# Two-phase MLPs on Trainium2: all up tiles, then all down products, both as seven half-size products, with the activations in DRAM between

## The chip, the cores and the metric

The kernel runs on one core of a Trainium2 chip. The metric is the device time of one launch in microseconds, as a median over runs; the profile is one further execution, recorded instruction by instruction.

The core has a matrix engine (TensorE, PE in the profile, with its weight loads as PEld), VectorE (DVE), ScalarE (ACT), GpSimd (POOL) and a queue processor that issues transfers (SyncE, SP). They run side by side and meet at semaphores only. Matmul results land in eight banks of PSUM; everything else lives in SBUF, 128 partitions wide.

## The reference

Two layers (a gated linear attention layer, then a sliding-window attention layer) run over 1024 prompt tokens and 64 sample tokens that share their weights, 1088 columns in the kernel. Each layer ends with an MLP, and only the MLPs are changed:

```python
D_MODEL, D_FF = 1024, 4096

def squared_relu_mlp(h, w_up, w_down):
    return jnp.square(jax.nn.relu(h @ w_up)) @ w_down

# in trunk, for each layer i, behind its mixer:
    x = x + rms_norm(o, norm_g[i, 1])
    h = rms_norm(x, norm_g[i, 2])
    x = x + rms_norm(squared_relu_mlp(h, mlp_w_up[i], mlp_w_down[i]), norm_g[i, 3])
```

## The kernel before

Activations lie features first: 8 tiles of 128 features by T = 1088 columns. Every float32 product is made of three matmuls on rounded operands: each operand is split into a high part (`hi`, a rounded copy, made by ScalarE) and a low part (`lo`, the difference of the two, made by VectorE for activations and by GpSimd for weights), and hi x hi, hi x lo and lo x hi are summed in PSUM. A weight *unit* is 128 x 1024 numbers (512 KB); units stream from DRAM through four slots (`w_raw`, whose place `w_lo` later takes, and `w_hi`).

An MLP has 32 up tiles (128 hidden features each) in 8 groups of four (`FF_GROUPS`, `FF_TILES`). A group is worked up and then down at once:

- Group 0 shares its time with the norm of the stage before (a `Border`): a first wave of 4 tiles x 3 column blocks (384, 384 and 320 columns), with the norm's work on all engines in between; `keep` is the norm's factor by column. Then `first_down`, plain.
- Groups 1 to 6 (`PAIRED`) stand in a loop: four up tiles as plain products (`dense_set`: 8 k x 3 passes x 3 blocks = 72 matmuls a tile), then `paired_down`: for each of four pairs p of output tiles, seven products of half size (the scheme of Strassen and Winograd: 2 x 2 blocks of the weights by 2 x 2 blocks of the activations, 7 products in place of 8). A product takes 2 tiles kappa x 3 passes x 2 halves of 272 columns. The sums of blocks that it needs are made on the way: of activations by VectorE (`add`), of weights by VectorE (`mix`: three subtractions, from the pair's unit into a second slot). VectorE adds each product from its bank to `y` (`take_product`, line 1402); the basis of `y` is turned once before and once after (`change_basis`).
- Group 7 goes up plainly and down in the order in which the next norm wants the result (`end_part`).

Activations never leave SBUF. ScalarE squares and rounds (`square`, `high`, `high_pair`), VectorE takes up tiles (`take_up`, line 1367) and makes the low parts (`low`, line 1390), GpSimd makes the weights' low parts (line 219 for plain units, line 266 for a pair: 768 and 1024 columns). The order on each engine is written out by hand; a bank is given back by a semaphore that TensorE waits for (`slot_free`), and SP loads a unit when the slot's last matmul is reported (`load_groups`).

## Time and profile before

| what | value |
|---|---|
| median of three runs | 2476.63 us (2475.12 to 2477.98) |
| the profiled execution's own time | 2476.98 us |
| its span, first to last instruction | 2475.2 us |
| TensorE busy | 2419.3 us, 98% |
| VectorE, ScalarE, GpSimd busy | 50%, 38%, 25% |
| mean granted TensorE clock | 0.992 |
| DRAM traffic | 117.74 MB read, 19.40 MB written |

The span is cut into instructions; the profile gives their start and duration, what they waited for, and the chain of work that ended last, followed back from the end. A line number is that of the kernel before, and can be a helper's. A matmul's duration in the profile overlaps its neighbours', so that the pace is read from runs of matmuls in the chain and not from single ones. The kernel's four stages follow one another: the first mixer, the first MLP, the second mixer, the second MLP, with a norm's work laid over each border.

### The profile page before, as it was taken

Reading aid. Unit: us, or ns where it says so; the run is one execution under the profiler, and the core shown is the slowest. Engines: PE = TensorE matmul, PEld = TensorE weight load, DVE = VectorE, ACT = ScalarE, POOL = GpSimd, SP = SyncE. Lnnn points to the kernel's source line nnn. Section 1 sums busy time; section 2 is a strip of 40 time slices with the busy share of each in tenths; the row PEclk is TensorE's granted clock in tenths of the full one; section 3 lists DMA queues with packets and bytes.
Section 4 is the critical chain, followed back from the end, with each engine's and each line's share of the span. In section 5 each row is a group of like instructions: output and inputs, shape, how many; then the busy total and the mean of one; then the engine's idle time right before and its main releaser. Section 6 shows DMA issues by size and latency. Waiting matters only on the chain.

```text
span 2475.2 us, 45129 instructions
## 1 busy us (share of the span) xinstructions
PE 2419.3 (98%) x18094; PEld 2289.4 (92%) x18094; DVE 1240.9 (50%) x2325; ACT 935.3 (38%) x1826; POOL 626.4 (25%) x352
## 2 busy tenths in 40 slices
PE   8999999999999999999999999999999999999998
PEld 8888887799999999999999877699999999999997
DVE  6554455418245545545548344516435455445546
ACT  5454544527222232232226455536412322322222
POOL 0101020116213223322326101014313223233233
PEclk9999999999999999999999999899999999999999
DMA  3101011015111011111115100014211111111024
GB/s 113 44 18 51 19 42 41 22 47 167 60 35 60 31 45 59 42 34 59 51 47 161 62 27 19 31 35 135 75 43 44 34 59 51 34 51 59 26 80 132
DMA packets 62725, 139.03 MB, mean 56 GB/s; under 512 B 8544, under 2 KB 39520, under 8 KB 62592
## 3 DMA queue, kind: packets, MB, share of 16 engines
q1 hardware_dynamic: 54720, 130.51, 16.3%
q10 hardware_dynamic: 7808, 6.56, 0.9%
q8 instruction: 94, 1.54, 0.3%
q14 instruction: 39, 0.32, 0.0%
q0 software_dynamic: 64, 0.10, 0.0%
HBM read 117.74 MB, written 19.40 MB: 55 GB/s over the span
## 4 chain that ended last, share of the span: by engine, by line
PE 88%; DVE 6%; ACT 3%; issue 2%; ACTq 0%; POOL 0%; DVEq 0%; POOLq 0%
PE banks L326 32%; PE banks L310 22%; PE banks L1176 20%; PE banks L2242 4%; PE banks L2377 1%; PE banks L2396 1%; DVE y L753 1%; DVE norm_acc_x L713 1%; PE banks L1752 1%; PE banks L1733 1%; PE banks L1720 1%; PE banks L1760 1%; ACT banks L625 1%; PE banks L2386 1%; DVE norm_acc L702 1%
## 5 line engine op out<-in xcount | busy, mean ns | idle before, releaser
L219 POOL TENSOR_TENSOR w_lo<-w_raw,w_hi 128x1024 fp32r<-128x1024 f32 x116 | 285.5, 2466 | 1036.4 <-ACT w_hi L214 1036.0
L310 PE MATMUL banks<-h_hi,w_hi 128*128 128x384 f32 (+1 forms) x1224 | 423.3, 346 | 4.7 <-DVE h_lo L2807 2.1
L310 PE MATMUL banks<-h_lo,w_hi 128*128 128x384 f32 (+1 forms) x1224 | 404.6, 331 | 0.0
L310 PE MATMUL banks<-h_hi,w_lo 128*128 128x384 f32 (+1 forms) x1224 | 404.2, 330 | 0.0
L266 POOL TENSOR_TENSOR w_lo<-w_raw,w_hi 128x768 fp32r<-128x768 f32 x96 | 202.4, 2129 | 638.9 <-DVE w_raw L252 638.9
L1402 DVE TENSOR_TENSOR y<-banks,y 128x544 f32<-128x544 f32 x336 | 243.3, 724 | 201.8 <-PE banks L1176 197.4
L326 PE MATMUL banks<-h_hi,w_hi 128*128 128x384 f32 (+1 forms) x1368 | 301.9, 329 | 2.0 <-DVE y L1402 2.0
L326 PE MATMUL banks<-h_lo,w_hi 128*128 128x384 f32 (+1 forms) x1368 | 301.3, 328 | 0.0
L326 PE MATMUL banks<-h_hi,w_lo 128*128 128x384 f32 (+1 forms) x1368 | 301.3, 328 | 0.0
L310 PEld LDWEIGHTS banks<-h_hi,w_hi 128*128 128x128 f32 x1224 | 232.0, 190 | 27.3 <-issue 19.3
L326 PEld LDWEIGHTS banks<-h_hi,w_hi 128*128 128x128 f32 x1368 | 233.5, 188 | 2.4 <-issue 2.4
L326 PEld LDWEIGHTS banks<-h_hi,w_lo 128*128 128x128 f32 x1368 | 233.8, 188 | 0.0
L326 PEld LDWEIGHTS banks<-h_lo,w_hi 128*128 128x128 f32 x1368 | 233.7, 188 | 0.0
L310 PEld LDWEIGHTS banks<-h_lo,w_hi 128*128 128x128 f32 x1224 | 232.5, 190 | 1.3
L310 PEld LDWEIGHTS banks<-h_hi,w_lo 128*128 128x128 f32 x1224 | 231.7, 189 | 0.0
L214 ACT CAST w_hi<-w_raw 128x1024 fp32r<-128x1024 f32 x132 | 137.9, 1046 | 189.7 <-DMA w_raw<-in_units 188.8
L1176 PE MATMUL banks<-mlp_a_hi,w_hi 128*128 128x272 f32 x768 | 158.5, 288 | 0.0
L1176 PE MATMUL banks<-mlp_a_lo,w_hi 128*128 128x272 f32 x768 | 158.4, 288 | 0.0
L1176 PE MATMUL banks<-mlp_a_hi,w_lo 128*128 128x272 f32 x768 | 158.2, 288 | 0.0
L1367 DVE SCALAR_TENSOR_TENSOR mlp_a_raw<-banks,keep 128x768 f32<-128x768 f32 (+1 forms) x60 | 40.7, 720 | 209.1 <-PE banks L326 209.1
L2884 DVE COPY_PREDICATED gla_att<-gla_masks,banks 128x128 f32<-128x128 uint8 (+1 forms) x108 | 31.8, 295 | 176.5 <-PE banks L2362 174.1
L1176 PEld LDWEIGHTS banks<-mlp_a_lo,w_hi 128*128 128x128 f32 x768 | 120.3, 189 | 0.0
(238 smaller groups left out, 4481.9 us busy)
## 6 DMA issues: line engine op xcount, KB each, us to landing
w_raw<-in_units SPq DMA_DIRECT2D x180, 512.0 KB, 3.5
x_scratch<-y SPq DMA_DIRECT2D x48, 192.0 KB, 2.6
norm_x<-x_scratch SPq DMA_DIRECT2D x28, 192.0 KB, 3.3
x_scratch<-y SPq DMA_DIRECT2D x24, 160.0 KB, 1.8
norm_x<-x_scratch SPq DMA_DIRECT2D x20, 160.0 KB, 2.9
y<-in_x SPq DMA_DIRECT2D x16, 192.0 KB, 4.9
out_y<-y SPq DMA_DIRECT2D x16, 192.0 KB, 3.3
norm_x<-in_x SPq DMA_DIRECT2D x12, 192.0 KB, 3.2
```

Of the source, the lines that this page charges most:

```text
L214: self.chip.nc.scalar.copy(self.chip.w_hi[:, s], self.chip.w_raw[:, s]).then_inc(self.hi_done, 1)
L219: c.nc.gpsimd.tensor_tensor(c.w_lo[:, s], c.w_raw[:, s], c.w_hi[:, s].bitcast(F32), ALU.subtract).then_inc(self.ready, 1)
L266: c.nc.gpsimd.tensor_tensor(c.w_lo[:, s, at], c.w_raw[:, s, at], c.w_hi[:, s, at].bitcast(F32), ALU.subtract).then_inc(self.pair_ready, 1)
L310: mm = chip.nc.tensor.matmul(out, w, x, start=(first and n == 0), stop=(last and n == 2))
L326: mm = chip.nc.tensor.matmul(chip.banks[:, bank0 + b, 0:WIDTH[b]], w, x[:, k, COLS[b]], start=(k == 0 and n == 0), stop=(k == n_k - 1 and ...
L625: nc.scalar.activation(out, y, ACT.Square).then_inc(self.s.squared_x, 1)
L702: self.chip.nc.vector.tensor_tensor(acc, before, square, ALU.add).then_inc(self.s.summed, 1)
L1176: mm = nc.tensor.matmul(chip.banks[:, bank + c, 0:half], w, x[:, c * half:(c + 1) * half], start=(not prod.adds and kappa == 0 and n == 0) ...
L1367: op = nc.vector.scalar_tensor_tensor(out=out, in0=bank, scalar=0.0, in1=keep, op0=ALU.max, op1=ALU.mult)
L1402: nc.vector.tensor_tensor(y, self.slot_banks(self.PRODUCTS[i].slot), y, ALU.add).then_inc(self.prod_added, 1)
L2242: mm = nc.tensor.matmul(out, x, y, start=(k == 0 and i == 0), stop=(k == KT - 1 and i == 2))
L2884: nc.vector.copy_predicated(a, self.masks[0:n, i, 0:n], chip.banks[0:n, self.X_BANK, i * P:i * P + n]).then_inc(self.att_step if i < 2 els ...
```

## The change

An MLP now runs in two phases. The first wave (4 tiles) stays. Then all other up tiles follow: two plain ones, whose time covers the making of the operands, and 13 *doubles* (`DOUBLES`) of two up tiles each, in seven half-size products over 4 pairs of k (7 x 4 x 6 = 168 matmuls of 272 columns). The sums of the activations' blocks (`sums_of_h`, from ScalarE's scaled copies `gain`) are made once for an MLP. A double's four result blocks are combined by VectorE from the banks (`double_until_c21`), with one copy by ScalarE, squared by ScalarE, and summed for the way down (`sums_of_act`); SP stores all seven blocks to DRAM (`store_set`, 1.95 MB). Up weights use four pairs of slots, two of them in the place of `y`, which is free at that time; VectorE does their `mix`.

Going down, 7 groups (`GROUPS`) of four hidden tiles are worked in 4 units each (28 units d, 7 x 2 x 6 = 84 matmuls of 272 columns). The seven operand blocks of the next group come back from DRAM in seven pieces (`load_piece`, 557 KB each), are rounded by ScalarE (`high_piece`), and their low parts are made by VectorE (`low_piece`, 1088 columns). Here GpSimd does the weights' `mix`, ahead of their low parts. The four tiles of the first wave go down last, plainly, in the norm's order. The three-pass products, the norms and the mixers are unchanged. The core of the diff (removed code, counters of semaphores and layout left out):

```diff
-FF_GROUPS = 8
-FF_TILES = 4
+FF_TILES = 32
+FIRST_TILES, PLAIN_TILES = 4, 2
+SETS = (FF_TILES - FIRST_TILES) // 2
+DOUBLES = SETS - 1
+GROUPS = SETS // 2
...
+    def mix(self, engine, ops, unit):
...
+        ops.tensor_tensor(two(to[:, 0:2 * QUARTER]), of(raw, 0)[:, None, :].to_broadcast([P, 2, QUARTER]),
+                          two(raw[:, QUARTER:3 * QUARTER]), ALU.subtract).then_inc(self.mixed, 1)
+        engine.wait_ge(self.mixed, n + 1)
+        ops.tensor_tensor(of(to, 2), of(raw, 2), of(to, 0), ALU.subtract).then_inc(self.mixed, 1)
+        engine.wait_ge(self.mixed, n + 2)
+        ops.tensor_tensor(of(to, 3), of(to, 2), of(raw, 3), ALU.subtract).then_inc(self.mixed, 1)
...
+    PRODUCTS = (Product(1, 0, False), Product(5, 1, False), Product(4, 2, False), Product(3, 0, True),
+                Product(2, 1, True), Product(6, 3, False), Product(7, 2, True))
...
     def tensor(self, pe):
...
+        def double_bank(n, i, first=False):
...
+            before, k = {0: (1, self.C11_TAKEN), 1: (1, self.C12_RAW), 2: (1, self.C21_RAW), 4: (0, self.C22_TWO),
+                         5: (1, self.C22_FULL), 6: (0, self.C22_THREE)}[i]
+            pe.wait_ge(self.stepped, self.step(n + -before, k))
...
+        def down_bank(d, i):
+            before, n = {0: (1, 4), 1: (1, 5), 2: (1, 7), 3: (0, 1), 4: (0, 2), 5: (1, 6), 6: (0, 3)}[i]
+            pe.wait_ge(self.y_added, self.adds(d + -before, n))
...
+        double(0, 0, first=True)
+        with pe.Fori(1, (DOUBLES + 1) // 2) as r:
+            double(2 * r + -1, 1)
+            double(2 * r, 0)
+        down(0, 0, first=True)
+        with pe.Fori(1, (GROUPS + 1) // 2) as r:
+            down(2 * r + -1, 1)
+            down(2 * r, 0)
...
     def sync(self, sp):
+        for n in range(1, DOUBLES - 1):
+            sp.wait_ge(self.prod_full, self.double_count(n - 1, 4))
+            for part in range(2):
+                ws.load_pair(sp, self.double_unit(n + 1, part))
+            store_set(n)
...
     def scalar(self, act):
+                a = self.first_act[:, j, COLS[b]]
                 nc.scalar.activation(a, a, ACT.Square).then_inc(self.first_squared, 1)
                 self.before.scalar_in_first_wave(act, b, j)
+                if b == NB - 1:
+                    gain(j)
+                    if j in (1, 2):
+                        ws.high(act, u0 + FIRST_TILES + j - 1)
...
     def vector(self, dve):
+        def sums_of_h(k):
...
+            dve.wait_ge(self.gained, self.gains(3 * k + 3))
+            nc.vector.scalar_tensor_tensor(out=self.s3_raw[:, k], in0=x21, scalar=gain, in1=of(self.S2), op0=ALU.mult,
+                                           op1=ALU.subtract).then_inc(self.stepped, 1)
...
                 self.before.vector_in_first_wave(dve, b, j)
+                if b == NB - 1:
+                    sums_of_h(j)
+        for part in range(2):
+            ws.mix(dve, nc.vector, self.double_unit(0, part))
+        for k in range(KT // 2):
+            r = self.row(k)
+            low(self.s_lo[:, r], self.s_raw[:, r], self.s_hi[:, r], self.operands(k + 1))
+        take_plain(0)
...
+        take_plain(1)
+        sums_of_act(0, self.squares(PLAIN_TILES))
+        for n in range(DOUBLES):
+            double_until_c21(n)
+            if n < DOUBLES - 1:
+                sums_of_act(n + 1, self.double_squares(n, 4))
+
+        for d in range(PAIRS * GROUPS):
+            g, p = divmod(d, PAIRS)
+            for i in range(self.N_PROD):
+                take_product(d, i)
+                if d == 0 and i < 3:
+                    low_piece(0, 4 + i)
+                if g < GROUPS - 1:
+                    piece = {(1, 2): 0, (1, 5): 1, (2, 1): 2, (2, 3): 3, (2, 5): 4, (3, 2): 5, (3, 5): 6}.get((p, i))
+                    if piece is not None:
+                        low_piece(g + 1, piece)
+                elif p in (1, 2) and i in (2, 5):
+                    low_first(2 * (p - 1) + (i == 5))
+            if d == 0:
+                sums_of_act(DOUBLES, self.double_squares(DOUBLES - 1, 4))
+            if g == GROUPS - 1:
+                turn_back(p)
...
     def gpsimd(self, pool):
+        for n in range(DOUBLES):
+            for part in range(2):
+                ws.low_pair(pool, self.double_unit(n, part))
+        for d in range(PAIRS * GROUPS):
+            if d == 0:
+                pool.wait_ge(self.prod_full, self.double_count(DOUBLES - 2, 6))
+            elif d == 1:
+                pool.wait_ge(self.prod_full, self.double_count(DOUBLES - 1, 6))
+            else:
+                pool.wait_ge(self.prod_full, self.down_count(d - 2, 6))
+            ws.mix(pool, ops, self.down_unit(d))
+            ws.low_pair(pool, self.down_unit(d))
```

A double's VectorE order is: combine products 0 to 2 into C22 (two adds, steps C22_TWO and C22_THREE), `mix` the next double's first weight pair, take a11, `mix` the second pair, then after product 5 complete C22, make and take a12 and a22, after product 6 make and take a21 (steps C12_RAW, C21_RAW).

## Rows read from the trace of the kernel before

**Rows 1.** The page, part 1: busy time, share of the span, instructions.
```profile
PE 2419.3 (98%) x18094; PEld 2289.4 (92%) x18094; DVE 1240.9 (50%) x2325; ACT 935.3 (38%) x1826; POOL 626.4 (25%) x352
```
**Rows 2.** Chain of waits in the first MLP's loop: start, us, what.
```profile
743.85 41.94 PE banks L1176 x336
785.78 48.00 PE banks L326 x288
```
**Rows 3.** Chain of waits, end of the first MLP's first wave.
```profile
624.07 10.57 PE banks L310 x72
634.63 0.63 issue
```
**Rows 4.** Stretches of 5 us, second MLP's first wave: busy by engine, clock, DMA.
```profile
1750.00:1755.00 5.00, 3.60 (x23) 3.28 (x22) 3.51 (x7) 3.81 (x9) 1.41 (x2) 0.98 0.19 66
1755.00:1760.00 5.00, 5.00 (x25) 4.97 (x25) 2.04 (x7) 1.66 (x4) 0.00 (x0) 0.68 0.02 3
```
**Rows 5.** Groups by form on VectorE: busy us, mean ns of one, idle before.
```profile
L1402 DVE TENSOR_TENSOR y<-banks,y 128x544 f32<-128x544 f32 x336 | 243.3, 724 | 201.8 <-PE banks L1176 197.4
L1390 DVE TENSOR_TENSOR mlp_a_lo<-mlp_a_raw,mlp_a_hi 128x544 fp32r<-128x544 f32 x72 | 51.8, 720 | 0.4
L247 DVE TENSOR_TENSOR w_raw<-w_raw 128x512 f32<-128x512 f32 x48 | 32.7, 682 | 0.0
L250 DVE TENSOR_TENSOR w_raw<-w_raw 128x256 f32<-128x256 f32 x48 | 20.4, 425 | 1.7
L1453 DVE TENSOR_TENSOR mlp_a_lo<-mlp_a_raw,mlp_a_hi 128x1088 fp32r<-128x1088 f32 x6 | 7.8, 1292 | 13.9 <-ACT mlp_a_hi L1324 13.9
```
**Rows 6.** Groups by form on ScalarE.
```profile
L1292 ACT CAST mlp_a_hi<-mlp_a_raw 128x544 fp32r<-128x544 f32 x72 | 46.6, 647 | 2.1
L257 ACT CAST w_hi<-w_raw 128x768 fp32r<-128x768 f32 x48 | 40.0, 834 | 153.2 <-DMA w_raw<-in_units 152.8
L259 ACT CAST w_hi<-w_raw 128x1024 fp32r<-128x1024 f32 x48 | 50.6, 1055 | 96.4 <-DVE w_raw L252 96.4
L1324 ACT CAST mlp_a_hi<-mlp_a_raw 128x1088 fp32r<-128x1088 f32 x6 | 6.6, 1104 | 0.2
L614 ACT ACTIVATE norm_sq<-y,gains 128x384 f32<-128x384 f32 x28 | 17.0, 607 | 1.4 <-POOL y L768 1.1
L616 ACT CAST h_hi<-norm_sq 128x384 fp32r<-128x384 f32 x28 | 14.4, 514 | 0.9
```
**Rows 7.** Groups by form on GpSimd.
```profile
L266 POOL TENSOR_TENSOR w_lo<-w_raw,w_hi 128x1024 fp32r<-128x1024 f32 x48 | 115.5, 2406 | 0.0
L266 POOL TENSOR_TENSOR w_lo<-w_raw,w_hi 128x768 fp32r<-128x768 f32 x48 | 88.9, 1853 | 638.9 <-DVE w_raw L252 638.9
L768 POOL TENSOR_TENSOR y<-y,mlp_s_raw 128x384 f32<-128x384 f32 x8 | 7.9, 1006 | 5.7 <-DVE y L753 5.7
```
**Rows 8.** Timeline of VectorE: start us, us, instruction, count, idle before it.
```profile
576.95 1.41 DVE L274 TENSOR_TENSOR w_lo<-w_raw,w_hi 128x1024 fp32r<-128x1024 f32 x1
...
624.56 0.49 DVE L1354 SCALAR_TENSOR_TENSOR mlp_a_raw<-banks,keep 128x320 f32<-128x320 f32 x1 [1.36 <-ACT keep L648]
...
695.95 1.35 DVE L1367 SCALAR_TENSOR_TENSOR mlp_late_t_raw<-banks,keep 128x768 f32<-128x768 f32 x2 [5.92 <-PE banks L326]
...
751.48 0.72 DVE L1402 TENSOR_TENSOR y<-banks,y 128x544 f32<-128x544 f32 x1 [0.77 <-PE banks L1176]
...
1241.01 3.50 DVE L1453 TENSOR_TENSOR mlp_a_lo<-mlp_late_t_raw,mlp_a_hi 128x1088 fp32r<-128x1088 f32 x1
```
**Rows 9.** Timeline of GpSimd.
```profile
576.25 2.99 POOL L768 TENSOR_TENSOR y<-y,norm_x 128x384 f32<-128x384 f32 x2 [3.71 <-DVE y L753]
...
749.40 4.21 POOL L266 TENSOR_TENSOR w_lo<-w_raw,w_hi 128x768 fp32r<-128x768 f32 x2 [18.91 <-DVE w_raw L252]
...
1238.71 8.07 POOL L219 TENSOR_TENSOR w_lo<-w_raw,w_hi 128x1024 fp32r<-128x1024 f32 x2 [5.79 <-ACT w_hi L214]
```
**Rows 10.** The page, part 6: DMA issues, KB each, median us to landing.
```profile
w_raw<-in_units SPq DMA_DIRECT2D x180, 512.0 KB, 3.5
```

More of the change, by code:

```diff
@@ L1104, in tensor @@
         for b in range(NB):
[L1105 to L1106 removed]
+            for j in range(FIRST_TILES):
+                n = FIRST_TILES * b + j
                 if b == 0:
@@ L1199, in paired_down, with product @@
-        def paired_down(g):
+        for j in range(PLAIN_TILES):
+            ws.wait_ready(pe, u0 + FIRST_TILES + j)
+            if j == 0:
+                pe.wait_ge(self.first_taken, self.firsts(self.FIRSTS - 1))
+            else:
+                self.before.keep_ready(pe, NB - 1)
+            for k in range(KT):
+                mm = dense_set(chip, self.PLAIN_BANKS[j], k, KT, k * P, j, chip.h_hi, chip.h_lo)
+            mm.then_inc(self.prod_full, 1)
+            ws.finish()
+        def product(i, operands, weights):
+            prod, half = self.PRODUCTS[i], HALF_T // 2
+            bank = self.SLOT_BANKS[prod.slot]
+            for n_k, (k, (place, n)) in enumerate(zip(operands, weights)):
+                at = prod.block % 4 * QUARTER + n * P
+                w_hi, w_lo = (w[:, prod.block // 4, at:at + P] for w in ws.tiles(place)[:2])
+                x_hi, x_lo = self.operand(i, k, chip.h_hi, self.s_hi), self.operand(i, k, chip.h_lo, self.s_lo)
+                last = n_k == len(operands) - 1
+                for m, (w, x) in enumerate(((w_hi, x_hi), (w_hi, x_lo), (w_lo, x_hi))):
+                    for c in range(2):
+                        mm = nc.tensor.matmul(chip.banks[:, bank + c, 0:half], w, x[:, c * half:(c + 1) * half],
+                                              start=(not prod.adds and n_k == 0 and m == 0), stop=(last and m == 2),
+                                              skip_group_check=True)
+                        if m == 0 and c == 0:
+                            ws.tell_used(mm)
+                yield n_k
+            mm.then_inc(self.prod_full, 1)
@@ L1232, in end_part @@
+                    if p == 0:
+                        pe.wait_ge(self.a_ready, self.piece_count(g, i))
+                    for _ in product(i, operands, weights):
+                        pass
+        double(0, 0, first=True)
[6 more added lines that the diff above has]
+            down(2 * r, 0)
         def end_part(b, m, k):
-            if b == 0 and k == 0 and m % 2 == 0:
-                ws.wait_ready(pe, u0 + 8 * last + FF_TILES + m // 2)
@@ new lines, in scalar @@
+        for k in range(KT // 2):
+            act.wait_ge(self.stepped, self.steps(4 * k + 4))
+            nc.scalar.copy(self.s_hi[:, self.row(k)], self.s_raw[:, self.row(k)]).then_inc(self.a_hi_done, 1)
+        for part in range(2):
+            ws.high_pair(act, self.double_unit(0, part))
+        act.wait_ge(self.stepped, self.steps(self.PLAIN_STEP + 1))
+        tiles = [self.act[:, 2 * j:2 * j + 2] for j in range(PLAIN_TILES)]
+        square(tiles[0])
+        act.wait_ge(self.prod_full, self.plains(PLAIN_TILES))
@@ new lines, in combine, with relu @@
+        def combine(n, k, out, left, right, op, before=None):
+            if before:
+                dve.wait_ge(self.stepped, self.step(n, before))
+            nc.vector.tensor_tensor(self.halves(out), left, right, op).then_inc(self.stepped, 1)
+        def relu(n, out, source, half, before):
+            dve.wait_ge(self.stepped, self.step(n, before))
+            nc.vector.scalar_tensor_tensor(out=out, in0=source, scalar=0.0, in1=keep[half], op0=ALU.max,
+                                           op1=ALU.mult).then_inc(self.stepped, 1)
```

883 lines of the change are left out of this document (462 added, 421 removed).

## The prediction

> **What bounds the kernel now.** I read the page first: TensorE is busy for 98% of the span [rows 1], so the questions are how many matmul columns remain and what new gaps open. Next the chain of waits inside an MLP: it is TensorE alone, 48.00 us for four up tiles (288 matmuls of 384, 384 and 320 columns) and then 41.94 us for one group's products (336 matmuls of 272 columns), without a gap [rows 2]. That is 166.7 ns and 124.8 ns a matmul, in both shapes 0.46 ns a column: a half-size product pays nothing extra, and saved columns are saved time as long as nobody makes TensorE wait. Last I read the MLP's first stretch, where other engines decide: the last block's tiles take 3.52 us each, then 0.63 us of issue [rows 3], and before them a gap of 1.4 us (the second MLP's shown: 3.60 us busy of 5) after which the granted clock was at the lower of its two levels, 1.2 and 2.4 GHz, for some 3.2 of the next 5 us (mean 0.68) [rows 4].
>
> **The gain: fewer columns.** Per MLP the kernel before issues 2304 + 576 = 2880 wide matmuls (up; groups 0 and 7 down) and 6 x 4 x 7 x 2 x 6 = 2016 narrow ones. After: 288 + 144 + 288 = 720 wide (first wave, two plain tiles, end) and 13 x 7 x 4 x 6 + 28 x 7 x 2 x 6 = 4536 narrow. So 2160 x 0.1667 = 360.0 us go and 2520 x 0.1248 = 314.6 us come: 45.4 us less per MLP, 90.8 us in all. TensorE's pace becomes 21.0 us for a pair of up tiles and 10.5 us for one unit of down products.
>
> **The price: engines that must keep that pace.** My prices, from the groups of instructions: VectorE on 544 columns 0.72 us, with a PSUM source or without, on 1088 columns 1.29, so 1.05 ns a column plus 0.15 (1632 columns: 1.86); `mix` 0.68 + 2 x 0.425 = 1.53 [rows 5]. ScalarE 0.65 on 544, 1.10 on 1088, 0.83 and 1.06 on the two halves of a weight pair; a scaled copy costs 0.09 more than a cast of the same size, so 0.74 on 544 [rows 6]. GpSimd 1.85 on 768 and 2.41 on 1024 columns, 2.16 ns a column plus 0.19, which also gives the 1.01 of 384 [rows 7]. `mix` on GpSimd shows in no row: by that line 1.30 + 2 x 0.74 = 2.8 us, with its two own waits some 3.2. Bounds: the 1.53 of VectorE below, twice the line (5.6) above.
>
> What decides is that VectorE and GpSimd exclude each other. A VectorE `w_lo` issued at 576.95 took 1.41 us, ending 1.1 us after GpSimd's running add would have ended (576.25 + 1.01); GpSimd's next add then waited for it, 2.99 us for two [rows 8, 9]. At 1241.01 a 1.29 us difference took 3.50, and two GpSimd differences worth 4.8 took 8.07. But a VectorE add with a PSUM source at 751.48, in the middle of GpSimd's work of 749.40 to 753.61, took its usual 0.72 [rows 8, 9]. So an instruction that reads two SBUF operands waits for GpSimd's whole running instruction, and the other way round. The kernel before hardly collides; the new one does so in each stretch.
>
> *Start of an MLP.* In the last block the new `gain` and `sums_of_h` stand between one tile's take and the next: 0.49 + 0.5 (square) + 3 x 0.74 + 4 x 0.72, with waits 6.15 us a tile against TensorE's 3.52. The first take is at 624.56 [rows 8]; the third, which frees the banks for the plain tiles, comes two rounds and one collision (2.4 us with unit 4's difference) later, at 639.8, where TensorE is free at 634.6: 5 us. Behind it VectorE's queue goes on: four rounds 24.6, collisions 4.8, two `mix` 3.1, four differences of 1632 columns 7.4, two collisions with pair differences 4.25, one plain take 1.35 [rows 8], which is 624.6 + 45.5 = 670.1. TensorE is ready at 634.6 + 24.0 = 658.6. In all 11.5 us, and 0.5 more on S3's operands: 12. Without a collision 2.5, with two more 15.
>
> *Up, 12 more doubles.* In 21.0 us VectorE has 5 combines and 4 relus of 0.72, 4 sums and two `mix`: 12.4 us; ScalarE about 7; GpSimd 8.5. In order: first `mix` from 9.8 to 11.4 us, GpSimd's pair to 15.8 (the second `mix` gets in between: 17.4), second pair to about 21.8. Its last half is wanted 4.5 us into the next double, at 25.5. The sums end 7.4 us into the next double, and only combine C22_TWO waits, wanted at 12. The 1.95 MB that `store_set` writes must be out before a11 is taken again; 512 KB land in 3.5 us [rows 10], so four times that is about 14 us, and the take may slip to 20 before TensorE's next product 0 misses it. Behind `store_set` in SP's queue stand only weights that are wanted 15 us later. Zero, then, hidden under products 2 to 6; if that cover is gone, 1 us a double or 13 an MLP.
>
> *Up to down.* `low_piece` 4, 5, 6, the first takes and `sums_of_act` share VectorE's queue while GpSimd mixes. Product 2 waits 0.6 for C21_RAW; products 5 and 6 wait 1 and 2 for pieces that are 1.29 us each and blocked by pair differences; product 3 of the second unit waits for a take behind four sums, which alternate with three mix steps and a difference: 4 x 0.72 + 2.8 + 1.85 = 7.5 us, 3.5 of it uncovered. 7 us; bounds 2 and 10.
>
> *Down, steady.* ScalarE now waits in its queue for pieces to land, with the next pair's copies behind; but SP issues them a unit ahead, and 557 KB take about 3.7 us [rows 10]. GpSimd waits for TensorE to leave a weight pair before it mixes the next; only its own differences queue behind. Per unit GpSimd needs 3.2 + 4.3 = 7.5 of 10.5 us; VectorE 7 takes (4.6 queued at 0.65) and, in 4 units, 7 pieces of 1.29. Exclusive use is 4 x 7.1 + 9.0 = 37.4 of 42 us: it fits, but not in any order. `low_piece` after take 2 comes when ScalarE has done the pair first, so GpSimd's 1024-column difference is running, to 7.9 us; piece to 9.2, three takes to 11.1, the next piece meets GpSimd's new `mix` (10.7 to 12.0) and ends at 13.3, take 6 at 13.95. TensorE wants that at 10.5 + 3.0 = 13.5: half a us, up to three times a group. Six groups x 1.5 + 1 for the last (`low_first`, `turn_back`) = 10 us. Bounds 0 (VectorE gets in first) and 43 (`mix` at 5.6 us: GpSimd and the pieces then need 1.6 us more than a unit has, 27 times).
>
> The moved `mix` alone: on VectorE it took 1.53 us a unit [rows 5] and TensorE never waited for it [rows 2]; on GpSimd it takes 2.8 and is as exclusive, so exclusive use goes from 32.2 to 37.4 of 42 us a group. The Trainium skill, "Perfetto Trace Analysis", section "Optimizing Scalar/DVE Operations", has a rule that speaks against this: as the two engines share an SBUF read port, moving work from one to the other might not help. By that rule the move gives nothing back and the time drifts to the slower rival's; by the rows the group still fits into its 42 us, and I keep 2448.
>
> *End, loads, clock.* The last units land 3.5 us after issue [rows 10] and have 8 us: nothing. The two long stalls at the start will each drop the clock; a 1.4 us gap cost 1.6 us by the halved stretch [rows 4], so 3.2 per MLP, bounds 0 and 6. Leaving out `a_hi` and `first_low` in the first wave should close the 1.4 us gap: -1.5.
>
> **Sum.** -45.4 + 12 + 0 + 7 + 10 + 3.2 - 1.5 = -14.7 us per MLP, -29.4 for two. The profiled execution took 2476.98 us (span 2475.2 and 1.8 around it); its runs' median is 2476.63. Forecast: 2476.98 - 29.4 = 2447.6, say 2448 us, 1.2% faster.
>
> **Rivals.**
> *The collisions are hidden.* If VectorE mostly gets in first, prices are the lower ones: -45.4 + 2.5 + 2 + 0 + 0 - 1.5 = -42.4 per MLP, 2392 us; half-way to my forecast 2420. For it: exclusive use fits in every stretch. Against: pieces are issued just when pair differences run. Time about 2408, chance 0.25.
> *GpSimd becomes the bound going down, and the kernel is slower.* Place: `mix` in `gpsimd`, 28 units an MLP. Beside 4.3 us of differences and 2.3 us of VectorE pieces it may take 4.0 us of the 10.5; each us more costs 27 per MLP, so from 4.9 us on the whole gain is gone. For it: a repeated first operand, and three steps that wait for each other, which no row shows on GpSimd; a VectorE `mix` cost TensorE nothing [rows 2]. Against: GpSimd's three sizes lie on one line [rows 7], VectorE's repeated operand cost nothing extra [rows 5]. At 5 us: 2448 + 2 x 27 - 2 x 10 = 2482, at 5.4 about 2503. Chance 0.17.
> *The stalls eat the gain.* Start 15, change of phase 10, down 16, clock 6: -45.4 + 47 - 1.5, about 2477. Chance 0.08.
>
> **Chances and range.** Forecast 0.50 (2425 to 2471 us), hidden 0.25, no change 0.08, slower 0.17. A measurement of this kernel can tell 0.2% (5 us) from no change: faster 0.75, same 0.08, slower 0.17. The range leaves out the corner where every cover holds (below 2400) and a GpSimd bound past 5.4 us (above 2500): 2400 to 2500.
>
> **What would show it.** Chain of waits: pieces of matmuls at 124.8 ns, 21.0 us a double without another engine between them. Gaps: about 5 and 6.5 us around the two plain tiles, each followed by a half-clock stretch; about 7 us over the first two units going down; three short ones a group after that, each ended by a take (product 2's bank). GpSimd's `mix` at 1.30 and 0.74 us; `low_piece` at 1.3 to 3.7. I am wrong if the doubles are longer than 21.2 us (then the up phase hides less than I think), if GpSimd never idles going down (the slower rival), or if the two gaps at the start are under 2 us.

## The result, and the profile of the changed kernel

The changed kernel takes 2458.22 us (median of four runs, 2453.82 to 2461.53) beside 2476.57 us before: ratio 0.9923, 95% interval 0.9907 to 0.9939, 0.8% faster. The forecast was 2448 us, 1.2%. A second set of four runs of the same kernel gave 0.9921 (0.9898 to 0.9943). The profiled execution took 2461.53 us, span 2459.7.

The page of the changed kernel, part 1, answers to [rows 1]:

```profile
PE 2356.7 (96%) x18814; PEld 2215.0 (90%) x18814; DVE 1599.3 (65%) x2469; ACT 1015.4 (41%) x1910; POOL 966.1 (39%) x580
```

TensorE's work fell by 63 us of busy time, but the span only by 15.5: TensorE idles more than before. To see where, each MLP is measured from the first matmul of its last first-wave block (320 columns, 24 matmuls in the chain) to the first of its end part (120 matmuls in the chain). The chain's pieces in the kernel before (start us, us, what):

```profile
619.84 3.63 PE banks L310 x24
...
1272.68 21.20 PE banks L310 x120
...
1754.77 5.17 PE banks L310 x24
...
2409.09 21.20 PE banks L310 x120
```

and in the changed kernel, with the doubles between them in the first MLP:

```profile
619.98 3.63 PE banks L298 x24
...
667.55 251.27 PE banks L1205 x1992
...
1265.32 21.20 PE banks L298 x120
...
1747.68 3.63 PE banks L298 x24
...
2393.33 21.20 PE banks L298 x120
```

So the first MLP went from 652.84 to 645.34 us (-7.5), the second from 654.32 to 645.65 (-8.7). That is the whole difference in this profile: the first block starts at 619.84 and 619.98 us, from the end of the first to the block of the second it is 482.1 and 482.4 us, behind the second 66.1 and 66.4.

How much time TensorE loses follows from a floor. At the paces of [rows 2, 3] the new work of this stretch is 14.2 (96 matmuls of 320 columns) + 0.6 (norm) + 24.0 (two plain tiles) + 4536 x 0.1248 = 566.1, in all 604.9 us; the kernel before, with 45.4 us more of columns, has 650.3. Before, 2.5 us were lost above the floor; now it is 40.4. They lie in three places of the first MLP: 47.57 us to the first double in place of 38.8 (8.8 lost); 251.27 us for 1992 matmuls worth 248.6 (2.7 lost); 346.5 us behind for 2544 matmuls worth 317.5 (29.0 lost). Busy time by stretch (us; then for PE, PEld, DVE, ACT and POOL busy us and instructions; granted clock; DMA share; GB/s):

```profile
635.00:640.00 5.00, 0.98 (x3) 1.01 (x4) 3.84 (x3) 1.09 (x3) 2.13 (x1) 0.72 0.00 0
640.00:645.00 5.00, 5.00 (x21) 5.00 (x20) 3.63 (x3) 2.23 (x4) 2.69 (x1) 0.59 0.91 316
...
680.00:940.00 260.00, 260.00 (x2078) 260.00 (x2078) 194.90 (x232) 85.03 (x113) 115.23 (x53) 1.00 0.41 151
940.00:1000.00 60.00, 51.93 (x384) 50.40 (x384) 47.00 (x51) 20.93 (x23) 35.66 (x22) 0.94 0.52 181
...
985.00:990.00 5.00, 3.80 (x19) 3.46 (x18) 3.29 (x4) 3.04 (x3) 4.84 (x4) 0.54 0.00 0
...
1000.00:1250.00 250.00, 239.46 (x1887) 235.90 (x1886) 199.40 (x198) 81.72 (x84) 180.34 (x114) 1.00 0.37 129
```

While the doubles run (680 to 940), TensorE is busy throughout and does 2078 matmuls where full pace makes 2083: a double takes 20.97 us, as its 168 matmuls do at 0.1248. The change of phase (940 to 1000) has 384 matmuls where full pace makes 481: 12.1 us lost. The phase down (1000 to 1250) has 1887 where full pace makes 2003: 14.5 us. The instruction counts say this more sharply than the busy time (239.46 of 250), which the modelled ends of matmuls stretch; a few records can be missing from a count. The gaps themselves, in TensorE's timeline (in brackets the idle time before the instruction, and what ended it):

```profile
639.02 1.24 PE L314 MATMUL banks<-h_hi,w_hi 128*128 128x384 f32 x3 [4.31 <-DVE mlp_first_act L1620]
...
667.55 0.52 PE L1205 MATMUL banks<-h_hi,w_hi 128*128 128x272 f32 x2 [2.02 <-DVE mlp_act L1542]
...
962.71 0.52 PE L1205 MATMUL banks<-h_hi,w_hi 128*128 128x272 f32 x2 [2.98 <-DVE y L1600]
...
983.89 0.52 PE L1205 MATMUL banks<-h_hi,w_hi 128*128 128x272 f32 x2 [2.29 <-DVE y L1600]
...
1022.03 0.52 PE L1205 MATMUL banks<-mlp_s_hi,w_hi 128*128 128x272 f32 x2 [1.02 <-DVE y L1604]
```

All five are ended by VectorE giving a bank back; the first two stand at the start, the next two in the change of phase, the last in the phase down. Why VectorE is late going down, in the chain of one stall and the timelines of VectorE and GpSimd beside it (three views of the changed kernel, one fence each):

```profile
1004.60 3.63 DMA w_raw<-in_units
...
1008.36 1.31 POOL w_raw L240
...
1011.32 1.05 ACT w_hi L253
...
1012.38 1.01 ACT h_hi L1397
...
1013.45 3.22 issue
```

```profile
1013.41 3.33 DVE L1513 TENSOR_TENSOR h_lo<-h_raw,h_hi 128x1088 fp32r<-128x1088 f32 x1 [0.61 <-ACT h_hi L1397]
1016.67 2.37 DVE L1604 TENSOR_TENSOR y<-banks,y 128x544 f32<-128x544 f32 x3
```

```profile
1009.74 0.74 POOL L243 TENSOR_TENSOR w_raw<-w_raw 128x256 f32<-128x256 f32 x1
...
1011.37 4.23 POOL L261 TENSOR_TENSOR w_lo<-w_raw,w_hi 128x768 fp32r<-128x768 f32 x2
```

GpSimd's `mix` takes 1.31 and 0.74 us, the prices that the forecast drew from a line through [rows 7]. ScalarE rounds the weight pair first and the piece behind it, so that the piece's low part is issued at 1013.4, when the second of GpSimd's two pair differences (1011.37 to 1015.60) has just begun. The piece, 1.29 us by itself [rows 5], takes 3.33, and three takes stand queued behind it. In [rows 8, 9] this was seen at two places of the kernel before; by the groups by form of the changed kernel it is common among the pieces (from 1000 to 1250 us they take 1.28 to 3.34 us each):

```profile
L1513 DVE TENSOR_TENSOR h_lo<-h_raw,h_hi 128x1088 fp32r<-128x1088 f32 x64 | 135.4, 2116 | 21.5 <-ACT h_hi L1397 19.0 <-ACT h_hi L1403 2.5
L1513 DVE TENSOR_TENSOR mlp_s_lo<-mlp_s_raw,mlp_s_hi 128x1088 fp32r<-128x1088 f32 x42 | 89.8, 2139 | 12.9 <-ACT mlp_s_hi L1397 12.7
L243 POOL TENSOR_TENSOR w_raw<-w_raw 128x256 f32<-128x256 f32 x56 | 66.8, 1193 | 4.4
```

A piece takes 2.1 us on average, and GpSimd's steps lose to the pieces in turn (1193 ns for 740).

That chain has two readings. By my theory the exclusion of VectorE's piece and GpSimd's difference, in the order in which they are issued, costs the time. But the chain begins with a DMA: each stall can be followed back to weights that land 3.6 us after their issue (rival A: late weights set the pace), or to GpSimd's mix behind them (rival B: GpSimd's work is too long). The runs below separate these.

### The profile page after: what moved, and what is told of

It is laid out like the page before. It is cut to its first block, busy times and chain, and to the rows that moved or that the text cites. A ratio compares the mean times of both kernels' runs of the same rounds, so it can differ in the third digit from the quotient of the medians.

```text
span 2459.7 us, 46195 instructions
## 1 busy us (share of the span) xinstructions
PE 2356.7 (96%) x18814; PEld 2215.0 (90%) x18814; DVE 1599.3 (65%) x2469; ACT 1015.4 (41%) x1910; POOL 966.1 (39%) x580
## 4 chain that ended last, share of the span: by engine, by line
PE 68%; DVE 12%; issue 7%; ACT 5%; DMA 4%; POOL 3%; ACTq 0%; SPq 0%; DVEq 0%; POOLq 0%
PE banks L1205 28%; PE banks L298 25%; PE banks L2446 4%; DMA w_raw<-in_units 4%; DVE y L1604 3%; POOL w_raw L240 1%; DVE mlp_s_lo L1513 1%; PE banks L2581 1%; ACT w_hi L253 1%; PE banks L2600 1%; PE banks L1956 1%; PE banks L1937 1%; PE banks L1924 1%; POOL w_raw L243 1%; ACT mlp_s_raw L1389 1%
## 5 line engine op out<-in xcount | busy, mean ns | idle before, releaser
L298 PE MATMUL banks<-h_hi,w_hi 128*128 128x384 f32 (+1 forms) x1416 | 487.8, 344 | 3.7 <-DVE w_lo L269 1.4
L298 PE MATMUL banks<-h_lo,w_hi 128*128 128x384 f32 (+1 forms) x1416 | 467.8, 330 | 0.0
L298 PE MATMUL banks<-h_hi,w_lo 128*128 128x384 f32 (+1 forms) x1416 | 467.2, 330 | 0.0
L261 POOL TENSOR_TENSOR w_lo<-w_raw,w_hi 128x768 fp32r<-128x768 f32 (+1 forms) x164 | 372.4, 2293 | 184.5 <-DVE w_raw L245 147.2
L1205 PE MATMUL banks<-h_hi,w_hi 128*128 128x272 f32 x1312 | 275.0, 291 | 28.1 <-DVE y L1604 10.2
L1205 PE MATMUL banks<-h_lo,w_hi 128*128 128x272 f32 x1312 | 272.2, 289 | 0.0
L1205 PE MATMUL banks<-h_hi,w_lo 128*128 128x272 f32 x1312 | 272.0, 289 | 0.0
L1205 PE MATMUL banks<-mlp_s_hi,w_hi 128*128 128x272 f32 x984 | 207.8, 293 | 16.8 <-DVE y L1604 13.5
L1205 PE MATMUL banks<-mlp_s_hi,w_lo 128*128 128x272 f32 x984 | 204.1, 290 | 0.0
L1205 PE MATMUL banks<-mlp_s_lo,w_hi 128*128 128x272 f32 x984 | 203.1, 288 | 0.0
```

The source lines that it names most:

```text
L261: self.chip.nc.gpsimd.tensor_tensor(lo[:, i, at], raw[:, i, at], hi[:, i, at].bitcast(F32), ALU.subtract).then_inc(self.pair_ready, 1)
L298: mm = chip.nc.tensor.matmul(out, w, x, start=(first and n == 0), stop=(last and n == 2))
L1205: mm = nc.tensor.matmul(chip.banks[:, bank + c, 0:half], w, x[:, c * half:(c + 1) * half], start=(not prod.adds and n_k == 0 and m == 0), ...
```

## The experiments

Ratios are to the kernel before, run beside it on the same chip; a per cent is 24.8 us. All edits are made to the changed kernel. An MLP is given as the stretch from its last first-wave block to its end part, from the one execution that was profiled; outside of the two MLPs these executions took 1167 to 1174 us, so that stretches and ratios can differ by some 6 us.

**The changed kernel again.** 

> The changed kernel itself, once more, beside the next two on the same chip: 2455 to 2462 us, 0.6 to 0.9% faster than the kernel before.

2457.21 us, ratio 0.9921 (0.9898 to 0.9943); MLPs of 644.0 and 644.8 us. The reference for the rest is 0.9923.

**A piece with one operand.** The low part of the pieces is left out: one operand is multiplied by zero.

```diff
         def low_piece(g, i):
-            low(self.piece(i, g, chip.h_lo, self.s_lo), self.piece(i, g, self.h_raw, self.s_raw),
-                self.piece(i, g, chip.h_hi, self.s_hi), self.piece_count(g, i))
+            dve.wait_ge(self.a_hi_done, self.piece_count(g, i))
+            nc.vector.tensor_scalar(self.piece(i, g, chip.h_lo, self.s_lo), self.piece(i, g, self.h_raw, self.s_raw), 0.0,
+                                    None, ALU.mult).then_inc(self.a_ready, 1)
```

> This kernel leaves out the low part of the activations' pieces: in place of the difference of two SBUF operands, VectorE multiplies one operand by zero, over the same 1088 columns and at the same places. My theory (the loss going down is a two-operand difference and a GpSimd difference shutting each other out, in the order in which they are issued): the blocked waits go, down stretches run at TensorE's pace, and of the some 28 us lost per MLP behind the doubles 15 to 22 come back: 2415 to 2430 us. Rival A (the weights land too late, so that mix, pair differences and TensorE wait) and rival B (the length of GpSimd's mix): neither changes, 2452 to 2463 us.

2429.07 us, ratio 0.9793 (0.977 to 0.9816): 1.3%, 32 us less than the changed kernel, inside what my theory said. But not for its reason. VectorE's timeline of this kernel:

```profile
1006.66 2.77 DVE L1517 TENSOR_SCALAR h_lo<-h_raw 128x1088 fp32r<-128x1088 f32 x1 [0.67 <-ACT h_hi L1397]
...
1011.64 0.72 DVE L1517 TENSOR_SCALAR h_lo<-h_raw 128x1088 fp32r<-128x1088 f32 x1
```

The multiply needs 0.72 us for 1088 columns where the difference needs 1.29 and, with one SBUF operand, is still blocked: 2.77 us where GpSimd's differences run. The condition in my prediction, two SBUF operands, was too narrow. What did change are pieces that are 0.57 us shorter and blocked a little less (716 to 2782 ns from 1000 to 1250 us, median 816 or 1817 by destination); that the whole gain comes from this is not shown by itself.

**A piece that reads nothing.** The same place and size, but zeros are written.

```diff
         def low_piece(g, i):
-            low(self.piece(i, g, chip.h_lo, self.s_lo), self.piece(i, g, self.h_raw, self.s_raw),
-                self.piece(i, g, chip.h_hi, self.s_hi), self.piece_count(g, i))
+            dve.wait_ge(self.a_hi_done, self.piece_count(g, i))
+            nc.vector.memset(self.piece(i, g, chip.h_lo, self.s_lo).bitcast(F32), 0.0).then_inc(self.a_ready, 1)
```

> This kernel leaves out the low part of the activations' pieces: in place of the difference VectorE writes zeros over the same 1088 columns, at the same places, and reads nothing from SBUF. If a piece is blocked because it reads through what GpSimd uses, no piece lasts longer than its own time (under 1.3 us) here, and the time falls below that of the one-operand kernel, whose pieces lasted 0.72 us or, blocked, up to 2.77: 2415 to 2427 us. Rival: any VectorE write beside GpSimd is blocked; then pieces still take up to 2.8 us and the time stays at 2427 to 2432 us.

2424.6 us, ratio 0.9786 (0.977 to 0.9803). The pieces of the first MLP by line (shortest, median and longest ns), and, in a fence of their own, VectorE's takes in the changed kernel, which add a bank to `y` in SBUF:

```profile
L1517 DVE MEMSET h_lo<- x28: 965/965/965, 931.5 to 1197.6; 128x1088 f32 x28
L1517 DVE MEMSET mlp_s_lo<- x21: 965/965/965, 938.4 to 1193.9; 128x1088 f32 x21
```

```profile
L1604 DVE TENSOR_TENSOR y<-banks,y x176: 709/725/728, 948.5 to 1260.0; 128x544 f32<-128x544 f32 x176
```

All 49 take 965 ns, beside the same GpSimd work (23 of them are issued while a GpSimd instruction runs): a write that reads no SBUF was never blocked. The takes read one SBUF operand, as the multiply does, and were never blocked either (0.709 to 0.728 us in 176 cases, at least 59 of them issued while a GpSimd instruction ran). So the number of SBUF operands alone does not decide. In time the kernel is not to be told from the one before it (the intervals overlap), so the expected further gain is not shown. The Trainium skill, "SBUF — State Buffer", section "Who interferes with whom", has a rule that covers all of these: copies, casts and `tensor_scalar` can run in a mode that takes the port that VectorE shares with GpSimd, the second to be issued waits for the whole instruction of the first, and outside of that mode an instruction with at most one SBUF input does not contend. The traces agree (2.77 us for the multiply against 0.965 for the write and 0.73 for the takes).

**Late pieces.** Nothing is left out; only the order changes, of VectorE's pieces and, to match, of ScalarE's roundings.

```diff
-    piece = {(1, 2): 0, (1, 5): 1, (2, 1): 2, (2, 3): 3, (2, 5): 4, (3, 2): 5, (3, 5): 6}.get((p, i))
+    piece = {(0, 5): 0, (1, 4): 1, (1, 5): 2, (2, 4): 3, (2, 5): 4, (3, 4): 5, (3, 5): 6}.get((p, i))
...
-                    for i in ((), (0, 1, 2), (3, 4), (5, 6))[p]:      # ScalarE
+                    for i in ((0,), (1, 2), (3, 4), (5, 6))[p]:
```

> The same instructions; only the places of the low pieces in VectorE's queue change: all behind takes 4 and 5 of a unit, when GpSimd's pair differences are over (they run from 3.7 to 7.9 us of a unit's 10.5), the first already in the first unit of a group. My theory: the gaps of the steady part go, about 16 us per MLP, the change of phase keeps its own: 2424 to 2438 us. Rivals A and B (late weights, mix too long): the order of the pieces does not matter, 2452 to 2463 us.

2437.5 us, ratio 0.9815 (0.9793 to 0.9837): 27 us less than the changed kernel, with the same instructions. MLPs of 632.5 and 636.3 us. VectorE's pieces by form, and the phase down:

```profile
L1513 DVE TENSOR_TENSOR h_lo<-h_raw,h_hi 128x1088 fp32r<-128x1088 f32 x64 | 97.7, 1526 | 8.9 <-ACT h_hi L1397 6.4 <-ACT h_hi L1403 2.5
L1513 DVE TENSOR_TENSOR mlp_s_lo<-mlp_s_raw,mlp_s_hi 128x1088 fp32r<-128x1088 f32 x42 | 55.3, 1317 | 0.1
```

```profile
1000.00:1250.00 250.00, 245.00 (x1948) 244.13 (x1947) 174.19 (x208) 81.79 (x85) 165.07 (x113) 0.99 0.39 134
```

The pieces fall from 2.1 us to 1.5 and 1.3, nearly their own 1.29, and 61 more matmuls fit into the same 250 us. GpSimd's mix has the same steps (blocked less now: its 256-column step takes 884 ns on average in place of 1193), and the weights land as late as before (3.6 and 3.7 us). Rivals A and B said no change.

**Weights one product later**, on the combined kernel (below).

```diff
-                sp.wait_ge(self.prod_full, self.down_count(d, 4))
+                sp.wait_ge(self.prod_full, self.down_count(d, 5))
```

> The combined kernel, with each unit's weights loaded one product (1.5 us) later going down. My theory: mix and pair differences come 1.5 us later, 5.2 to 9.4 of a unit's 10.5 us; the pieces behind take 4 are blocked for some 1 us but the takes still make it: 2 to 12 us more, 2406 to 2416 us. Rival A (the weights' landing sets the pace): 1.5 us a unit over some 50 units come through, 2445 to 2480 us.

2407.67 us, ratio 0.9712 (0.9696 to 0.9728), beside 0.9694 (0.9678 to 0.9711) of the combined kernel: 4 us, with intervals that overlap, where rival A said 42 or more. Late weights do not set the pace there, though the chain names them: of some 78 us of delay (26 units of each MLP by 1.5 us) at most a few came through.

**Mix on VectorE.** This undoes the move of the differences to GpSimd.

```diff
             if last:
+                ws.mix(dve, nc.vector, self.down_unit(0))
                 low_piece(0, 0)
...
                 take_product(d, i)
+                if i == 0 and d < PAIRS * GROUPS - 1:
+                    ws.mix(dve, nc.vector, self.down_unit(d + 1))
...
-            ws.mix(pool, ops, self.down_unit(d))
             ws.low_pair(pool, self.down_unit(d))
```

The first of these puts the first unit's mix into the queue of the last double.

> Going down the three mix steps go back to VectorE, right behind the first take of each unit; pieces stay where they are. My theory: exclusive use falls from 37.4 to 32.2 of 42 us a group, but the pieces still come while GpSimd's pair differences run: little comes back, 2445 to 2458 us. Rival B (GpSimd's mix sets the pace): the short gaps go, about 16 us per MLP come back, 2422 to 2435 us. Rival A (late weights): no change, 2454 to 2463 us.

2481.1 us, ratio 1.0006 (0.9995 to 1.0017): 20 us slower than the changed kernel; neither theory said that. Timelines of VectorE and of GpSimd there:

```profile
1024.60 0.68 DVE L240 TENSOR_TENSOR w_raw<-w_raw 128x512 f32<-128x512 f32 x1
...
1026.76 2.58 DVE L1513 TENSOR_TENSOR mlp_s_lo<-mlp_s_raw,mlp_s_hi 128x1088 fp32r<-128x1088 f32 x1
```

```profile
1026.34 5.26 POOL L261 TENSOR_TENSOR w_lo<-w_raw,w_hi 128x768 fp32r<-128x768 f32 x2 [7.76 <-DVE w_raw L245]
```

Here the two engines are tied in a ring: a blocked piece delays VectorE's takes and with them its mix, the mix releases GpSimd's differences late, and these meet the next pieces. GpSimd idles 7.76 us before its differences, so it was not its length. Where the 10 us of an MLP lie, its windows tell:

```profile
940.00:1000.00 60.00, 49.80 (x369) 47.78 (x368) 52.56 (x63) 22.85 (x25) 19.92 (x8) 0.97 0.47 168
1000.00:1250.00 250.00, 239.34 (x1861) 233.37 (x1860) 218.20 (x260) 79.50 (x82) 98.16 (x45) 1.00 0.38 133
```

Against the changed kernel these are 15 matmuls fewer in the change of phase (1.9 us) and 26 fewer going down (3.2 us); the other 5 us lie behind 1250 us, in the last group.

**Takes first.** Only the start of an MLP changes.

```diff
-                if b == NB - 1:
-                    sums_of_h(j)
+                if b == NB - 1 and j:
+                    sums_of_h(j - 1)
+        sums_of_h(FIRST_TILES - 1)
```

> Only the start of an MLP: in the last block each take stands one tile ahead of the sums of the tile before, so that VectorE does not wait for ScalarE's scaled copies with a take behind. My theory: the third take comes at TensorE's pace, the 4.3 us gap before plain tile 0 and its half-clock stretch go, and the second gap (2.0 and 4.4 us) closes as VectorE's queue ends some 8 us earlier: 6 to 10 us per MLP, 2438 to 2447 us. Rival: the second gap is set by the four long differences and the pair differences that exclude each other, so what the first gap gives is lost there again: 2452 to 2460 us.

2443.6 us, ratio 0.984 (0.9818 to 0.9863): 20 us less, MLPs of 636.6 and 639.7 us. The start of the first MLP by its window, in TensorE's timeline and in the chain (one fence each):

```profile
620.00:680.00 60.00, 58.22 (x392) 57.21 (x391) 48.27 (x58) 30.56 (x42) 19.76 (x8) 1.00 0.37 128
```

```profile
660.08 0.41 PE L1205 MATMUL banks<-h_hi,w_hi 128*128 128x272 f32 x2
...
666.02 0.52 PE L1205 MATMUL banks<-h_hi,w_hi 128*128 128x272 f32 x2 [0.91 <-DVE h_lo L1513]
```

```profile
621.51 3.63 PE banks L298 x24
...
668.56 243.75 PE banks L1205 x1944
```

Both gaps around the plain tiles are gone: the first double starts at 660.08, 38.6 us after the block in place of 47.6. TensorE then waits 1.8 us inside of it (0.85 and 0.91), and the granted clock of these 60 us is 1.00 (0.91 in the changed kernel): no stretch at the lower level. Each MLP won 6 to 9 us, in the first nearly all at the start: the doubles' first 1992 matmuls end 290.8 us after the block (48 of them stand before 668.56) in place of 298.8, 8.0 of its 8.8 us.

**Late sums.** The last set's sums and its store leave the change of phase.

```diff
-                    if d == 0:
+                    if d == 4 * PAIRS:
                         store_set(DOUBLES)
...
+        late = sums_of_act(DOUBLES, self.double_squares(DOUBLES - 1, 4))
...
+                if 1 <= g <= 4 and (p, i) == (0, 4):
+                    next(late)
...
-            if d == 0:
-                sums_of_act(DOUBLES, self.double_squares(DOUBLES - 1, 4))
```

Each `next(late)` makes one of the four sums.

> Only the last set's four sums and its store move: from the end of the first unit going down, one each into groups 1 to 4, the store behind them. My theory for the change of phase: the sums collide with GpSimd's mix and hold back the takes (gap of 3.0 us), and the store stands in the way of the third unit's weights (8.7 us to land, a stall of some 4 us and a half-clock stretch): both go, 5 to 6 us per MLP, 2446 to 2452 us. Rival: the pieces of the next group make the takes and the weights late by themselves: 2455 to 2461 us.

2442.58 us, ratio 0.9856 (0.9836 to 0.9876): 17 us less, more than my 6 to 12. The change of phase:

```profile
940.00:1000.00 60.00, 58.16 (x459) 57.26 (x458) 49.87 (x54) 22.96 (x25) 42.55 (x27) 1.00 0.50 176
```

459 matmuls in place of 384, 9.4 us, and the clock is 1.00 in place of 0.94. The weights that the expectation calls the third unit's are those of the fourth; here they land after 3.8 us.

**Up mix on GpSimd too.**

```diff
-            else:
-                ws.mix(dve, nc.vector, self.double_unit(n + 1, 0))
...
-            else:
-                ws.mix(dve, nc.vector, self.double_unit(n + 1, 1))
...
+            if n > 1:
+                pool.wait_ge(self.prod_full, self.double_count(n - 2, 6))
             for part in range(2):
+                if n:
+                    ws.mix(pool, ops, self.double_unit(n, part))
                 ws.low_pair(pool, self.double_unit(n, part))
```

> The weights' mix of doubles 1 to 12 goes to GpSimd as well, so that it does the differences of both phases. My theory: a double has room on both engines (VectorE 15.7, GpSimd 8.9 of 21.0 us; after the move some 13 and 14.5), doubles stay at 20.97 us: 2455 to 2462 us, no change from the changed kernel. Rival: GpSimd's longer work blocks combines and sums so that C22 or C21 come late: over 1 us a double, 2480 us or more.

2458.66 us, ratio 0.992 (0.9904 to 0.9937): no change. In 680 to 940 us TensorE is busy 260.0 of 260 as before, with VectorE at 147 us in place of 195 and GpSimd at 189 in place of 115. Going up, who makes the sums of the weights does not matter.

**The three moves together.** Late pieces, takes first and late sums.

> Late pieces, takes first and late sums together, nothing left out. If the three losses are separate (27, 16 and 10 us): 2402 to 2415 us, 2.5 to 3.1% faster than the kernel before, and TensorE's banks are waited for going down for under 4 us per MLP. Rival: one cover serves several of them, and what one frees another takes: 2420 to 2432 us.

2403.68 us, ratio 0.9694 (0.9678 to 0.9711), 3.1% faster than the kernel before; MLPs of 618.9 and 615.9 us. The three gains alone sum to 64 us, together they give 57: nearly separate. What is left lies at the end of the phase down:

```profile
1200.00:1240.00 40.00, 34.71 (x259) 33.84 (x258) 33.71 (x33) 10.14 (x11) 20.98 (x12) 0.96 0.32 105
```

**The last group in the same order.** The first wave's low parts and the turning back of `y` are moved as the pieces were.

```diff
-                elif p in (1, 2) and i in (2, 5):
-                    low_first(2 * (p - 1) + (i == 5))
-            if g == GROUPS - 1:
-                turn_back(p)
+                elif p in (1, 2) and i in (4, 5):
+                    low_first(2 * (p - 1) + i - 4)
+                elif p == 3 and i in (3, 4, 5):
+                    turn_back(i - 3)
+        turn_back(PAIRS - 1)
```

> The combined kernel, and in the last group the low parts of the first wave's tiles also go behind takes 4 and 5, the turning back of y into the last unit behind takes 3 to 5. My theory: the waits of the last two units (a 1024-column difference meets a piece, a turning step 2.86 us) go, 2 to 3 us per MLP: 2396 to 2402 us. Rival: the end of the MLP is set by the last weights, so what VectorE wins there is waited for anyway: 2401 to 2406 us.

2392.36 us, ratio 0.9657 (0.9641 to 0.9673): 3.4% faster than the kernel before, and 2.7% faster than the changed one. The gain over the combined kernel, 9 us, is more than my 4 to 6 for two MLPs. MLPs of 611.1 and 611.7 us, 6 to 7 above the floor. Its windows:

```profile
940.00:1000.00 60.00, 59.05 (x474) 58.86 (x473) 44.17 (x54) 21.57 (x23) 42.69 (x29) 1.00 0.45 158
1000.00:1200.00 200.00, 198.98 (x1597) 198.76 (x1596) 136.61 (x168) 68.02 (x70) 133.99 (x95) 1.00 0.42 148
1200.00:1240.00 40.00, 40.00 (x297) 40.00 (x297) 29.15 (x40) 13.12 (x15) 22.65 (x13) 1.00 0.29 92
```

**The same with the mix on VectorE.** The edit of the mix on VectorE, on top of the last kernel.

> The kernel with takes first, late sums, late pieces and the late last group, and going down the three mix steps on VectorE behind each unit's first take, as in the kernel with mix on VectorE. My theory: what cost 20 us there was the order (blocked pieces delay the mix, the mix delays the differences, these block the next piece); with the pieces behind takes 4 and 5 VectorE needs 7 x 0.65 + 1.53 + 2 x 1.28 = 8.6 of 10.5 us and the place of the mix costs little: 2390 to 2402 us. Rival: VectorE's queue is too full in itself, and GpSimd's mix is what makes room: 2408 to 2420 us, 16 us or more above the same kernel with the mix on GpSimd.

2404.81 us, ratio 0.9701 (0.9685 to 0.9718), 11 us above the same kernel with the mix on GpSimd and between the two expectations. Its windows decide where:

```profile
940.00:1000.00 60.00, 56.86 (x438) 56.31 (x439) 52.58 (x70) 22.02 (x25) 23.22 (x11) 0.97 0.43 152
1000.00:1200.00 200.00, 200.00 (x1607) 200.00 (x1607) 163.31 (x229) 69.91 (x72) 81.41 (x40) 1.00 0.42 145
```

From 1000 to 1200 us TensorE never waits: with the pieces in their places, the mix is free on either engine. The loss of 5.3 us in the first MLP is at the change of phase, where I had put the first unit's mix into the last double's queue: 438 matmuls where the mix on GpSimd has 474, with gaps of 2.64, 0.94 and 1.64 us (the mix on GpSimd has the 0.94 too). From 680 to 940 it has 2054 matmuls and the mix on GpSimd 2072. This place explains little of the earlier run's 20 us: there the change of phase cost 1.9 of 10 us an MLP, and the 8 behind it are gone here. So most of the 20 us comes from the order of VectorE's queue: 3.2 us an MLP where the early pieces close the ring, and 5 in the last group, whose two-operand instructions stand early too.

## Why the prediction was right, and where its terms were off

The direction, the place of each loss and the mechanism held; the size of the gain was 0.8% and not 1.2%, since the two terms behind the doubles were too small. That the sum is off by no more than 7.3 us an MLP is in part luck: these two are 12.0 us too small, and the start with its clock, 3.7 us too large, hides some of it. Per MLP, in us, with what the first MLP of the changed kernel shows:

| step | forecast | measured | from |
|---|---|---|---|
| columns | -45.4 | -45.4 | doubles of 20.97; the MLPs with the late last group come within 6 to 7 us of the floor made with it |
| start | +12 | +8.8 | 47.57 - 38.8 |
| clock | +3.2 | +2.7 | 251.27 - 248.6; the first half-clock stretch is in the row above |
| up | 0 | 0 | TensorE busy throughout from 680 to 940, 2078 matmuls of 2083 |
| up to down | +7 | +12.1 | 384 matmuls of 481 |
| down | +10 | +16.9 | 14.5 in 1000 to 1250, 2.4 outside |
| first-wave gap | -1.5 | 0 | it closed, by 1.6 us, but ahead of the stretch; see below |
| idle of before | not counted | -2.5 | 652.84 - 650.3 |
| sum | -14.7 | -7.4 | stretches: -7.5, second MLP -8.7 |

*Start.* The forecast had gaps of 5 and 6.5 us before the two phases; they are 4.31 and 2.02, the second just above the 2 us under which I would have called myself wrong (in the second MLP 4.3 and 4.4). VectorE's queue ends close to where it was said: the first double at 670.1, measured 667.55. The error is an addition: the half-clock stretch behind the first gap (0.72 and 0.59 in the rows above) makes the plain tiles longer, but the double waited for VectorE anyway, so that it ate the second gap instead of coming on top. Of two half-clock stretches only the one behind the last gap cost time.

*Up.* Zero was right for the reason given, and the run with the mix on GpSimd shows the room on both engines.

*Up to down* failed in size. I had the four sums that alternate with GpSimd's steps (1.35, 1.18, 1.19 and 2.22 us in the chain, one gap of 2.98). I did not have what hangs on them: SP waits for these sums to store the last set (958.6 and 962.05 us) and issues four of the next group's pieces behind it (962.5 to 964.7). The fourth unit's weights come next, when TensorE reports the product that they wait for, late by the gap of 2.98:

```profile
962.71 3.29 PE banks L1205 x24
...
966.01 8.71 DMA w_raw<-in_units
```

Behind a store of 0.8 MB and four pieces they took 8.71 us to land, and the fourth unit stalled by 0.43, 2.29 and 1.20 us with the clock at 0.54 behind it. I had looked at SP's queue for the doubles only, and had a half-clock stretch at the start only: by the mean clock of 0.94 over 60 us the one here is about 3.6 of the 12.1 us, an estimate. With the sums and the store moved, 9.4 of the 12.1 us went and the weights landed in 3.8 us.

*Down* failed in size. Product 2's bank as the late one, two or three stalls a group, and that the pieces are blocked by the pair differences were as forecast. But I priced a stall at 0.5 us, and it cost twice that: from 1000 to 1250 us TensorE's timeline has 14 gaps of 0.18 to 1.07 us, 10.3 us in all, and 14.5 us of matmuls are missing, 1.0 us a stall. The last group was priced at 1 us although `low_first` and `turn_back` are two-operand instructions at the same bad places: moving them brought some 4 to 5 us an MLP.

*First wave.* The 1.4 us gap did close, as forecast, but it stands ahead of the stretches measured here. From a run of 312 matmuls in the chain (start 497.82 us before, 499.58 after) to the block (619.84 and 619.98) it was 122.0 us and is 120.4, 1.6 us less, with no gap left in TensorE's timeline. In the sum this does not show, since the unchanged mixer ahead of it took 1.8 us longer in this profile, which is not explained (the run starts at 497.77 in the kernel with the late last group). In the second MLP the gap closed too, and with it went its half-clock stretch [rows 4]: the block's 24 matmuls took 5.17 us before and 3.63 after, which covers the 1.2 us that this MLP won more.

*Exclusion.* That VectorE and GpSimd shut each other out was right; that it takes two SBUF operands on VectorE was not the full condition (the one-operand multiply was blocked, the write of zeros never).

*The rivals.* GpSimd as the bound going down is refuted: its mix costs 2.8 us, as priced, and with better order the phase runs at 1597 of 1603 matmuls. The case in which the collisions are hidden, 2392 us by its lower prices, did not come by itself; put into order by hand the kernel takes 2392.36 (-41.7 and -42.6 us an MLP, where those prices gave -42.4). The third, that the stalls eat the whole gain, would have needed 47 us of them per MLP; 40.4 came. The rule of the Trainium skill, "Perfetto Trace Analysis", section "Optimizing Scalar/DVE Operations", that moving work between the two engines might not help, agrees with the two last kernels in the steady phase (1597 and 1607 matmuls in 200 us with the mix on either engine). It does not with the changed kernel's own order, where the move was worth 20 us.

What stays open: the 1.8 us of the mixer, how the last group's 5 us with the mix on VectorE come about, and whether a better place for the first unit's mix would make VectorE's version as fast.

## What to carry to other kernels

Where two engines exclude each other, busy time that fits says little: look at what runs on the other engine at the moment when an instruction is issued, and put the long two-operand instructions where the other engine is idle. Here the same instructions in another order, with the sums, the store and the takes moved too, were worth 2.7%, over three times the change itself; the pieces alone were worth 1.1%.

A chain of waits that begins with a DMA does not show that the DMA sets the pace: delay the transfer on purpose and see (1.5 us in each of 52 units cost 4 us).

An item that is moved or added at a border between phases should be followed through every queue behind it, SP's too; and a half-clock stretch costs only what no other wait would have filled.

## What the runs showed of the hardware that I had not expected

A multiply of one SBUF operand by a constant on VectorE took 0.72 us for 1088 columns where a difference takes 1.29, and was blocked by GpSimd's differences all the same (2.77 us). Writing zeros over the same columns took 965 ns in all of 49 cases beside the same GpSimd work, and adding a bank to one SBUF operand 0.709 to 0.728 us in 176.

On GpSimd a step with a repeated first operand over 512 columns took 1.30 us and one of 256 columns 0.74, on the line through its three known sizes.
